# Low splits around the norms' powers, gates and cross-attention in two lots, last sums on TensorE: a two-block model on one core

**Trace summary.** How to read it: one execution, slowest core, us unless ns; L and a number is a source line. 1 busy time by engine, 2 the same in 40 slices (tenths; PEclk the granted TensorE clock), 3 DMA queues, 4 the chain that set the end, 5 groups by cost and what they waited for, 6 DMA issues and landing times.

```text
span 1231.5 us, 22976 instructions
## 1 busy us (share of the span) xinstructions
PE 1164.9 (95%) x8942; PEld 1108.7 (90%) x8942; DVE 880.6 (72%) x1540; ACT 660.8 (54%) x1008; POOL 88.4 (7%) x79
## 2 busy tenths in 40 slices
PE   6999689998989999999999999999999999999996
PEld 6999588888989899999887899999999889999996
DVE  5765865366637787778597687888776876788876
ACT  5764123135536555556556665666565665566653
POOL 0064431020001000000000010000000000000000
PEclk9999779899989999999999999999999999999998
DMA  9542100254435555545431365555473224455541
GB/s 361 175 138 69 35 23 30 68 164 146 137 102 193 190 204 171 187 151 188 151 120 52 95 217 173 202 203 194 137 249 122 66 86 160 166 177 204 201 167 51
DMA packets 37680, 182.40 MB, mean 148 GB/s; under 512 B 4320, under 2 KB 4592, under 8 KB 29296
## 3 DMA queue, kind: packets, MB, share of 16 engines
q1 hardware_dynamic: 36896, 178.63, 42.7%
q0 software_dynamic: 720, 2.88, 0.6%
HBM read 180.45 MB, written 1.05 MB: 147 GB/s over the span
## 4 chain that ended last, share of the span: by engine, by line
PE 63%; issue 17%; DVE 14%; ACT 3%; DMA 1%; POOL 1%; DVEq 0%; ACTq 0%; POOLq 0%; SPq 0%
PE ps L660 17%; PE ps L661 16%; PE ps L662 16%; DVE w_lo L2011 5%; PE ps L1338 2%; ACT w_hi L1490 1%; PE ps L1364 1%; DMA raw<-in_ffn_b 1%; PE ps L1073 1%; PE ps L1351 1%; PE ps L1175 1%; DVE arena L2394 1%; PE ps L1186 1%; DVE hT_lo L2021 1%; PE ps L1185 1%
## 5 line engine op out<-in xcount | busy, mean ns | idle before, releaser
L2011 DVE TENSOR_TENSOR w_lo<-raw,w_hi 128x1024 fp32r<-128x1024 f32 (+4 forms) x243 | 383.3, 1587 | 90.5 <-ACT w_hi L1490 90.0
L660 PE MATMUL ps<-hT_hi,w_hi 128*128 128x256 f32 x1408 | 400.7, 285 | 15.4 <-DVE w_lo L2011 8.5
L661 PE MATMUL ps<-hT_lo,w_hi 128*128 128x256 f32 x1408 | 395.5, 281 | 0.0
L662 PE MATMUL ps<-hT_hi,w_lo 128*128 128x256 f32 x1408 | 395.4, 281 | 0.0
L1490 ACT ACTIVATE w_hi<-raw 128x1024 fp32r<-128x1024 f32 (+4 forms) x243 | 324.4, 1345 | 114.3 <-PE ps L662 97.3
L660 PEld LDWEIGHTS ps<-hT_hi,w_hi 128*128 128x128 f32 x1408 | 268.5, 191 | 22.8 <-DVE w_lo L2011 9.9
L662 PEld LDWEIGHTS ps<-hT_hi,w_lo 128*128 128x128 f32 x1408 | 269.4, 191 | 0.0
L661 PEld LDWEIGHTS ps<-hT_lo,w_hi 128*128 128x128 f32 x1408 | 268.7, 191 | 0.0
L660 PE MATMUL ps<-w_hi,hT_hi 128*128 128x378 f32 (+2 forms) x448 | 159.7, 356 | 15.6 <-DVE w_lo L2011 12.1
L660 PE MATMUL ps<-a_hi,w_hi 128*128 128x256 f32 x560 | 157.3, 281 | 3.8 <-DVE a_lo L2144 3.8
L662 PE MATMUL ps<-a_hi,w_lo 128*128 128x256 f32 x560 | 155.7, 278 | 0.0
(11 more groups left out here) (344 smaller groups left out, 1327.2 us busy)
## 6 DMA issues: line engine op xcount, KB each, us to landing
raw<-in_ffn_b SPq DMA_DIRECT2D x63, 1024.0 KB, 5.0
raw<-in_ffn_b SPq DMA_DIRECT2D x63, 512.0 KB, 5.0
raw<-in_win SPq DMA_DIRECT2D x32, 756.0 KB, 4.4
raw<-in_win SPq DMA_DIRECT2D x20, 776.0 KB, 5.9
raw<-in_wo SPq DMA_DIRECT2D x24, 512.0 KB, 4.0
raw<-in_wk SPq DMA_DIRECT2D x8, 512.0 KB, 3.8
raw<-in_wv SPq DMA_DIRECT2D x8, 512.0 KB, 4.5
raw<-in_wout SPq DMA_DIRECT2D x8, 512.0 KB, 4.7
```

The costliest lines, as they stand in the source:

```text
L660: pe.matmul(out, a_hi_, b_hi, start=start, stop=False)
L661: pe.matmul(out, a_hi_, b_lo, start=False, stop=False)
L662: return pe.matmul(out, a_lo_, b_hi, start=False, stop=stop)
L2011: dve.tensor_tensor(w_lo[:, slot, lo:hi], raw[:, slot, lo:hi], w_hi[:, slot, lo:hi].bitcast(F32), ALU.subtract).then_inc(lo_done[part], 1)
```

**Starting point.**

- median of 3 runs: 1229.7 us (1224.37 to 1237.63)
- profiled execution: 1233.33 us, span 1231.5 us, granted clock 0.974
- TensorE busy: 1164.9 us (95%)
- VectorE, ScalarE, GpSimd busy: 880.6, 660.8, 88.4 us
- TensorE in 122 to 160 us (mixer's scores): 25.34 of 38 us, granted clock 0.69
- TensorE in 272 to 282 us (values to mixed output): 7.53 of 10 us, clock 1.00
- TensorE in 340 to 352 us (cross-attention): 8.79 of 12 us, clock 0.82
- TensorE in 572 to 590 us (layer 0, first norm): 16.09 of 18 us, clock 1.00
- VectorE in 175 to 216 us (mixer's solve): 23.15 of 41 us

**Reference program.**

```python
mem_n = _rmsnorm(mem, mem_norm_w)
h = h + _hybrid_mixer(_rmsnorm(h, mix_norm_w[l]), ...)   # o = _norm_f32(o) * gain * silu(gate); matmul(o, w_out)
h = h + _memory_cross_attn(_rmsnorm(h, xattn_norm_w[l]), mem_n, wq, wk, wv, wo)
h = h + _conv_ffn(_rmsnorm(h, ffn_norm_w[l]), ffn_up[l], ffn_conv_w[l], ffn_down[l])
return _rmsnorm(h, final_norm_w)
# second block, for each of two layers
h = rms_norm(x, g_attn[l]); z = h @ w_in[l]
x = x + mix @ w_o[l]
h = rms_norm(x, g_ffn[l]); x = x + (jax.nn.silu(gate) * up) @ w_down[l]
return rms_norm(x, g_final)
```

**Patch.**

- In the FFNs and before the layers' first product, the low split of a chunk is cut in two; the norm's mean stands between the halves, and VectorE waits for GpSimd's power before the second half. The row of the scale is made before the third up product, not within it.
- The scale of two norms in a row is one power of four numbers: the second one's argument is `EPS * ms + gained`.
- Cross-attention gathers its heads in banks 0, 1, 4, 5; the first two are taken over, and the output product starts, before the other two.
- The mixer's gates are applied in two lots of 512 columns, between splits; the transposes of each lot stand within the last value chunk's products, which go bank by bank.
- The last norm's squares go straight to TensorE, eight tiles against ones, without VectorE's adds.
- The low split of the second key chunk is moved from the mixer's scores into its solve, and `chunk_states(0)` on TensorE behind the first transposes.

```diff
-            return stat[:, RS + 2 * k + t:RS + 2 * k + t + 1]
+            at = RS + (20 if k == N_MID else 2 * k) + t
+            return stat[:, at:at + 1]
...
+        def norm_no(k):
+
+            return k + 1
...
+        CROSS_BANKS = (0, 1, 4, 5)
...
+                if k == N_LAST:
+                    for i in range(KT):
+                        if i % 2 == 0:
+                            pe.wait_ge(n_sq, stat_no(k) + i // 2)
+                        for t in range(TT):
+                            ins = pe.matmul(ps[:, stat_bank(k), t:t + 1], squares_of(k)[:, i, t * P:(t + 1) * P], ones[:],
+                                            start=i == 0 and t == 0, stop=i == KT - 1 and t == TT - 1)
+                    ins.then_inc(n_col, 1)
+                    return
...
-                pe.wait_ge(n_rs, stat_no(k))
+                pe.wait_ge(n_rs, norm_no(k))
...
             def square_rows(c0):
 
-                for i in range(4):
-                    hi, lo = w(i % 2, 2048, D)
-                    for kk in range(2):
-                        chunk(c0 + i, kk)
-                        k = 2 * i + kk
-                        for t in range(TT):
-                            for half in range(2):
-                                ins = mm3(ps[:, 2 * t + half, :], hT_hi[:, k, t * P:(t + 1) * P],
-                                          hT_lo[:, k, t * P:(t + 1) * P], hi[:, kk, half * 512:half * 512 + 512],
-                                          lo[:, kk, half * 512:half * 512 + 512], k == 0, k == KT - 1)
-                        ins.then_inc(used, 1)
-
-            def output(c0, k, parts=(0, 1), o_hi=None, o_lo=None):
+                def rows(k, bank):
+                    t, half = bank // 2, bank % 2
+                    hi, lo = w(k // 2 % 2, 2048, D)
+                    return mm3(ps[:, bank, :], hT_hi[:, k, t * P:(t + 1) * P],
+                               hT_lo[:, k, t * P:(t + 1) * P], hi[:, k % 2, half * 512:half * 512 + 512],
+                               lo[:, k % 2, half * 512:half * 512 + 512], k == 0, k == KT - 1)
+
+                for k in range(6):
+                    chunk(c0 + k // 2, k % 2)
+                    for bank in range(4):
+                        ins = rows(k, bank)
+                    ins.then_inc(used, 1)
+                pe.wait_ge(sq_out, 4)
+                turn_mixed(0)
+                chunk(c0 + 3, 0)
+                chunk(c0 + 3, 1)
+                for bank in range(4):
+                    if bank == 3:
+                        turn_mixed(1)
+                    rows(6, bank)
+                    ins = rows(7, bank)
+                    if bank < 3:
+                        ins.then_inc(m["pe_vb"], 1)
+                ins.then_inc(used, 2)
...
+                    if bank_free and j % 2 == 0:
+                        bank_free(j // 2)
...
                 up(1, 1, 5, lambda: stat_col(k_left))
-                up(2, 0, 6, lambda: stat_row(k_left))
+                stat_row(k_left)
+                up(2, 0, 6)
...
-            pe.wait_ge(sq_out, 4)
-
-            turn_mixed()
-            pe.wait_ge(sq_out, 8)
-            outputs(C_OUT, lambda k: pe.wait_ge(t_lo, 4 if k >= 4 else 2))
+            outputs(C_OUT, lambda k: pe.wait_ge(t_lo, 4 if k >= 4 else 2), lambda bank: pe.wait_ge(sq_out, 5 + bank))
...
-            pe.wait_ge(at_ol, 4)
-            outputs(C_O, lambda k: None)
+            outputs(C_O, lambda k: pe.wait_ge(at_ol, 4 if k >= 4 else 2))
...
-                act.wait_ge(at_o, j0 + len(us))
                 for q in range(4):
-                    s(act.activation(hT_hi[:, 2 * q:2 * q + 2], ps[:, q].rearrange("p (a b) -> p a b", b=T), ACT.Copy), at_oh)
+                    if q == 2:
+                        split_now(C_O + 1)
+                    act.wait_ge(at_o, j0 + (4 if q >= 2 else 2))
+                    s(act.activation(hT_hi[:, 2 * q:2 * q + 2], ps[:, CROSS_BANKS[q]].rearrange("p (a b) -> p a b", b=T), ACT.Copy), at_oh)
...
-                pool.wait_ge(n_ms, stat_no(k))
-                power(stat[:, RS + 2 * k:RS + 2 * k + 2] if k != N_MID else stat[:, RS + 18:RS + 20], ms_of(k), 2, n_rs)
-                if k == N_MID:
-                    pool.wait_ge(n_ms, stat_no(k, 1))
-                    power(stat[:, RS + 2 * k:RS + 2 * k + 2], ms_of(k), 2, n_rs)
+                pool.wait_ge(n_ms, norm_no(k))
+                at, n = (18, 4) if k == N_MID else (2 * k, 2)
+                power(stat[:, RS + at:RS + at + n], stat[:, MS + at:MS + at + n], n, n_rs)
...
-                power(hstat[:, 32 + 16 * t:48 + 16 * t], hstat[:, 64 + 16 * t:80 + 16 * t], 16, m["pool_ors"])
+            for half in range(2):
+                out, in_ = (shaped(hstat[:, at:at + 32], (TT, 16))[:, :, 8 * half:8 * half + 8] for at in (32, 64))
+                s(pool.tensor_tensor(out, in_, shaped(K["neg_half"][:, 0:16], (2, 8)), ALU.pow), m["pool_ors"])
...
-                gained, rs = stat[:, MS + 18:MS + 20], stat[:, RS + 18:RS + 20]
+                ms, gained = stat[:, MS + 18:MS + 20], stat[:, MS + 20:MS + 22]
                 s(dve.tensor_scalar(gained, both[:, 2:4], 1.0 / D, None, ALU.mult))
-                s(dve.tensor_scalar(ms, both[:, 0:2], 1.0 / D, EPS, ALU.mult, ALU.add), n_ms)
-                dve.wait_ge(n_rs, stat_no(k))
-                s(dve.tensor_tensor(gained, gained, rs, ALU.mult))
+                s(dve.tensor_scalar(ms, both[:, 0:2], 1.0 / D, EPS, ALU.mult, ALU.add))
                 s.fence()
-                s(dve.tensor_tensor(gained, gained, rs, ALU.mult))
-                s.fence()
-                s(dve.tensor_scalar(ms, gained, EPS, None, ALU.add), n_ms)
-                dve.wait_ge(n_rs, stat_no(k, 1))
-                tot = stat[:, RS + 2 * k:RS + 2 * k + 2]
-                s(dve.tensor_tensor(tot, tot, rs, ALU.mult), mid_rs)
+                s(dve.scalar_tensor_tensor(out=gained, in0=ms, scalar=EPS, in1=gained, op0=ALU.mult, op1=ALU.add), n_ms)
...
                 sums(k)
+                dve.wait_ge(hi_done[0], c0 + 3 - 2 * n)
+                dve.tensor_tensor(w_lo[:, 0, 0:1024], raw[:, 0, 0:1024], w_hi[:, 0, 0:1024].bitcast(F32), ALU.subtract)
                 mean(k)
-                split_part(c0 + 2, 0, 3072, 0)
+                dve.wait_ge(n_rs, norm_no(k))
+                dve.tensor_tensor(w_lo[:, 0, 1024:2048], raw[:, 0, 1024:2048], w_hi[:, 0, 1024:2048].bitcast(F32), ALU.subtract).then_inc(lo_done[0], 1)
                 copy_row(k)
                 scaled(0, 0, 4)
...
             def oT_low(a):
                 for q in range(4):
+                    if q == 2:
+                        split_now(C_O + 1)
                     dve.wait_ge(at_oh, a + q + 1)
-                    s(dve.tensor_tensor(hT_lo[:, 2 * q:2 * q + 2], ps[:, q].rearrange("p (a b) -> p a b", b=T),
+                    s(dve.tensor_tensor(hT_lo[:, 2 * q:2 * q + 2], ps[:, CROSS_BANKS[q]].rearrange("p (a b) -> p a b", b=T),
                                         hT_hi[:, 2 * q:2 * q + 2].bitcast(F32), ALU.subtract), at_ol)
 
...
-                if n == 2:
-                    split_now(C_K + 1)
...
             chunk_states(0)
+            split_part(C_K + 1, 1, chunk_size(C_K + 1), 0)
             for lev in range(5):
+                if lev == 1:
+                    split_part(C_K + 1, 1, chunk_size(C_K + 1), 1)
...
-            splits_only(C_V, 4)
-            for t in range(TT):
-                dve.wait_ge(m["pool_ors"], t + 1)
-                o = xn[:, t].rearrange("p (h c) -> p h c", c=64)
-                s(dve.tensor_tensor(o, o, bc(hstat[:, 32 + 16 * t:48 + 16 * t].unsqueeze(2), 16, 64), ALU.mult))
+
+            def gated_mix(half, t):
+
+                dve.wait_ge(m["pool_ors"], half + 1)
+                at = 512 * half
+                o = xn[:, t, at:at + 512].rearrange("p (h c) -> p h c", c=64)
+                s(dve.tensor_tensor(o, o, bc(hstat[:, 32 + 16 * t + 8 * half:40 + 16 * t + 8 * half].unsqueeze(2), 8, 64), ALU.mult))
                 s.fence()
-                s(dve.tensor_tensor(xn[:, t], xn[:, t], z[:, t, ZG:ZG + D], ALU.mult), m["dve_on"])
-
-            dve.wait_ge(used, 2 * (C_V + 4))
-            turn_mixed()
+                s(dve.tensor_tensor(xn[:, t, at:at + 512], xn[:, t, at:at + 512], z[:, t, ZG + at:ZG + at + 512], ALU.mult),
+                  m["dve_on"] if t == TT - 1 else None)
+
+            split_now(C_V + 2)
+            for half, c in enumerate((C_V + 3, C_OUT)):
+                split_part(c, c % 2, chunk_size(c), 0)
+                gated_mix(half, 0)
+                split_part(c, c % 2, chunk_size(c), 1)
+                gated_mix(half, 1)
+            turn_mixed(0)
             split_now(C_OUT + 1)
+            turn_mixed(1)
             residual(C_OUT, 0, N_Q)
...
-                split_now(b + 2)
+                split_part(b + 2, b % 2, chunk_size(b + 2), 0)
                 mean(N_MID + 2 * l)
+                dve.wait_ge(n_rs, norm_no(N_MID + 2 * l))
```

(100 more changed lines are left out.)

**Predicted.** TensorE, busy 95% of the span, was taken to bound the kernel, so only its waits could be won back. Terms summed to 8.5 to 15.5 us; 11.5 us off 1229.7 gave 1218 us, range 1208 to 1228.

**After the run.** Faster: a run takes 1.2% less time than it did.

The changed kernel takes 1215.24 us (median of 20 executions, 1207.07 to 1226.95) against 1229.41 us (20, 1221.78 to 1237.63): ratio 0.988, 95% interval 0.9859 to 0.9901. One execution of the changed kernel (1226.95 us, over 1.5% above its fastest) counts as a slow one and is not in the ratio. The profiled execution took 1217.94 us, its span 1216.0 us. The products are as busy as before, 1163.5 us against 1164.9; the span shrank around them.

A forecast was written before the change was run, and what follows sets the result against it.

The forecast's parts named there:

- Cross-attention: At cross-attention's end, TensorE's 3.2 us wait for the low part of the gathered heads nearly all goes: 2.5 to 3 us.
- Layer 0's first norm: At the layers' first norm, one power and an earlier mean remove TensorE's 1.9 us wait for ScalarE's eviction: 1.5 to 2 us.
- Values to mixed output: At the mixed output, gates in lots and transposes among the value products win 2 to 3 us.
- Key split: The 2.53 us key split, in the chain of waits, moves to the solve where VectorE waits between levels: 1 to 2.5 us.
- Last norm: At the end, sums on TensorE leave only the last pair's four products behind the squares: 1.5 to 2 us less.
- FFN heads: In three FFN heads, VectorE's wait for the power costs about as much as the row gains: 0 to 1 us each.
- the way to 1235 us: VectorE idles at the powers in five places and waits for low splits outgrow the gains: 1235 us; chance of slower 0.05.

**Why the prediction was right, and which of its terms were not.**

The forecast was 1218 us (1208 to 1228); the kernel takes 1215.24 us against 1229.41, ratio 0.988 (0.9859 to 0.9901). The main cause is the one it named: work did not shrink, TensorE's waits between stages did. TensorE is busy 1163.5 us of a span of 1216.0, against 1164.9 of 1231.5. The largest single piece is cross-attention's end. With cross-attention's part put back alone the changed kernel takes 1219.12 us, 3.9 us more, and with this part applied alone to the kernel before it takes 5.2 us off (1228.84 to 1223.65, ratio 0.9923 to 0.9986). Put back one at a time, cross-attention's part, the values' and gates' order, the divided splits, and the key split with the last sums cost 3.9, 2.0, 1.2 and 2.75 us in the medians, 9.8 us of 14.2; the 95% interval of each of the four ratios overlaps the changed kernel's, so the sizes below rest on the traces. The single power of four numbers was not run apart.

The forecast's point, 1218 of 1229.7 us, lies just within 1%, which it gave a chance of 0.50; what came, faster by 1.2%, had 0.45.

Term by term:

- **Cross-attention, forecast 2.5 to 3 us, measured 3.2 to 3.5 in traces without low clock, 3.9 and 5.2 in medians.** The mechanism was right: TensorE's 3.2 us wait for the heads' low part is gone, since the first two heads are handed over while the others are computed. The term was too small because it counted only the wait. In the trace before, the granted clock fell to 1.2 GHz for 6.8 us right behind it (3.4 us lost), and the stage shrank by 6.98 us. But that was one execution: with the part put back, the wait of 3.2 us returned and the clock stayed at 2.4 GHz (stage +3.18 us). A wait costs its length and, in some executions, half of the low-clock time that follows. The Trainium skill, page "TensorE: Matmul & The Clock Gate", Part 1, says that activity releases the array's clock, that it is throttled again after idleness, and that the moment of its release varies from run to run. Here the clock's fall varied too: a granted clock of 0.50 in one trace and of 1.00 in the other behind the same 3.2 us. Why it did is open.
- **Layer 0's first norm, forecast 1.5 to 2, measured 3.7.** From the FFN's residual add to layer 0's it takes 135.74 to 135.77 us in five traces with both edits (one power of four numbers, the mean and the power between two halves of the split) and 139.47 and 139.48 in two without. The wait of 1.9 us explains half. Behind it, each of those two slower traces has 3.4 us at 1.2 GHz (1.7 us lost), and none of the five has it. With the divided splits alone put back and the single power kept, the wait was 0.9 us and the stretch 136.88 us: the divided split is needed for about half of the wait. That the single power removed the other half was not run apart.
- **Values to mixed output, forecast 2 to 3, measured 2.9.** This is the difference of the two kernels' traces (62.70 and 59.78 us), which have the same low clock and the same spacing of products here; put back alone it costs 2.0 us in the median. Gates between splits and transposes between products fill VectorE's and TensorE's gaps.
- **Key split, forecast 1 to 2.5, measured 2.1 to 2.5**: 2.5 in the means of all traces (238.4 against 235.9 us to the same event), 2.1 in those with the same time at the low clock.
- **Last norm, forecast 1.5 to 2, measured 0.4 to the kernel's end, at best 0.9.** The step that failed: I let only the last pair's four products stand behind the squares. The sums are 32 TensorE instructions of 0.11 us, 3.63 us in all, against 2.46 us for ScalarE's squares that feed them; they start behind the first squares and fall behind. So the sums are there 2.08 us after the last squares, where the way over VectorE's adds took 2.65. Where the clock fell to 1.2 GHz within the sums, nothing was won (8.67 us from the residual add to the first scaled product, against 8.58 with VectorE's sums).
- **FFN heads, forecast 0 to 1 us each, measured nothing that stands out.** The power on GpSimd fell from 2.68 to 0.70 us when VectorE left it alone, but the heads' length is the same within 0.4 us with either order in the first two FFNs (22.81 to 23.18 us), and the third's two sets of lengths overlap (23.13 to 24.57 us with the old order, 23.09 to 24.01 with the new). In the first two the chain of waits passes through a chunk's transfer (5.5 to 5.9 us), ScalarE's high part (1.9) and VectorE's low part (2.3), which the edit does not touch. VectorE's new waits for the powers, which the forecast named as the way to 1235 us, cost nothing that shows either.

The clock's share can be bounded over many executions. The mean granted clock is 0.9737 in 31 executions of the kernel before and 0.9771 in 19 of the changed one. As time at half clock that is (1 - 0.9737) x 2 x 1227 = 64.5 us against (1 - 0.9771) x 2 x 1213 = 55.6 us: 8.9 us less, worth at most 4.5 of the 14.2 us. With only cross-attention put back it is 58.4 us. So about two thirds or more is not the clock, and the traces put it at the waits. What stays open is how the clock's part divides among the places, and whether the change alters how often TensorE's products have the slower spacing. Each kernel has one trace with three FFN loops, one of them with the slower spacing, which is too few to tell.

The forecast took 11.5 us of a sum of 8.5 to 15.5, to allow for waits that reappear. The last norm's did, as work; the waits for low splits did not grow (20.7 us before, 18.9 after). The terms that were too small (cross-attention, layer 0) and those that were too large (last norm, FFN heads) nearly cancelled, which was luck: from the measured terms the sum is 12.3 to 15.2 us, an estimate that adds 3.2 to 5.2, 3.7, 2.9, 2.1 to 2.5 and 0.4 to 0.9.

**What to carry to other kernels.**

On a kernel whose TensorE is 95% busy, list its single waits at the seams between stages; each one that was removed and not replaced by work gave its own length, and more where the clock had fallen behind it. Hand over the first half of a stage's result while the second is computed, as cross-attention's heads here (3.5 us in a like pair of traces, 3.9 and 5.2 in medians). Before moving a sum to TensorE, count its instructions against the wait that it replaces: 32 x 0.11 us against 3.4 us was no bargain, and shortening a step that no one waits for (the power in the FFN heads, 2.68 to 0.70 us) gave nothing. Before reading a stretch's change from two traces, compare the time at the low clock and the spacing of TensorE's products in it. What is left to win here are the 2.2 to 2.6 us that TensorE waits for a low split in each FFN's loop, with the low clock behind half of these waits.

**What the runs showed of the hardware.**

TensorE has two spacings of its products at a granted clock of 1.00. In the FFN loops (float32r, 256 columns) they start either every 113.3 to 113.7 ns or every 117.3 to 117.8 ns, and the spacing stays the same from the loop's one wait of over 2 us to its end. Here are the same 80 us of the last FFN, TensorE busy throughout, first in the kernel before, then in the changed one: 709 products against 682.

```profile
1100.00:1180.00 80.00, 80.00 (x709) 80.00 (x708) 64.76 (x92) 47.56 (x62) 0.00 (x0) 1.00 0.59 203
```

```profile
1100.00:1180.00 80.00, 80.00 (x682) 80.00 (x681) 61.03 (x86) 42.79 (x56) 0.00 (x0) 1.00 0.53 179
```

A pass has 72 of these products, so TensorE needs 8.16 or 8.48 us for it. ScalarE's passes take 7.77 us at first, while it runs ahead, and then the 8.16 or 8.48 us of TensorE, as here in the changed kernel:

```profile
1143.30 0.42 ACT L1606 ACTIVATE a_hi<-arena 128x256 fp32r<-128x256 f32 x1 [1.25 <-DVE arena L2163]
1151.78 0.42 ACT L1606 ACTIVATE a_hi<-arena 128x256 fp32r<-128x256 f32 x1 [1.25 <-DVE arena L2163]
```

The long wait is TensorE's for VectorE's low split, 2.2 to 2.6 us, once in each loop. In 12 of the 24 loops of the eight traces the clock falls to 1.2 GHz for 3.4 us behind it, as in the changed kernel's last FFN, and in 12 it does not:

```profile
1061.14 0.41 PE L667 MATMUL ps<-hT_hi,w_hi 128*128 128x256 f32 x1 [2.30 <-DVE w_lo L2043]
```

```profile
1061.40:1064.80 3.40, 3.40 (x18) 3.40 (x18) 2.14 (x5) 1.74 (x4) 0.00 (x0) 0.50 0.73 243
```

These two things sort the lengths of all 24 loops, from first to last activation:

| spacing | no low clock | 3.4 us of low clock |
|---|---|---|
| 113 ns | 162.4 to 162.7 us (7 loops) | 164.1 to 164.3 us (8 loops) |
| 118 ns | 167.4 to 167.8 us (5 loops) | 168.9 to 169.1 us (4 loops) |

So a loop loses about 1.7 us by the low clock and about 5 us by the slower spacing, whatever the kernel, and with three loops in a kernel this is why one trace's FFN stretches must not be read as an effect. The spacing can change at a wait of TensorE (in the kernel before 118 ns up to a wait of 1.28 us at 1059 us, 113 ns behind it). No run here shows what sets it.
